# Down projection of a hybrid block: one low-part operation and one release per ordinary unit, in place of two

## The diff under test

In the down projection, for the ordinary units whose tokens' low parts were stored ahead (`stored_unit`), VectorE waits until both halves are rounded, makes the low parts of both by one operation of 2048 columns, and adds 2 to `lo_ready` at its end, where it made two operations of 1024 columns, each behind the rounding of its half and each adding 1. TensorE's code, ScalarE's and the loads are as they were.

```diff
             def stored_unit(unit):
 
-                for j in range(2):
-                    slot = (unit.place + j) % RING
-                    dve.wait_ge(hi_ready, unit.before + j + 1)
-                    rest(w_lo[:, slot, :], raw[:, unit.slot, j * HALF:(j + 1) * HALF], w_hi[:, slot, :]).then_inc(lo_ready, 1)
+                slot = unit.place % RING
+                dve.wait_ge(hi_ready, unit.before + 2)
+                rest(w_lo[:, slot:slot + 2, :], two(raw[:, unit.slot, :]), w_hi[:, slot:slot + 2, :]).then_inc(lo_ready, 2)
```

## What the kernel has to compute

```python
def conv_ffn(h, w_up, conv_w, w_down):
    s = h.shape[1]
    up = h @ w_up
    upp = jnp.pad(up, ((0, 0), (CONV_WIDTH - 1, 0), (0, 0)))
    conv = sum(upp[:, i:i + s] * conv_w[i] for i in range(CONV_WIDTH))
    gate, val = conv[..., :D_FF], conv[..., D_FF:]
    return (jax.nn.gelu(gate, approximate=True) * val) @ w_down
...
        h2 = rms_norm(x, ln_pre_ffn)
        x = x + rms_norm(conv_ffn(h2, w_up, conv_w, w_down), ln_post_ffn)
```

## Where the time went without the edit

| | before |
|---|---|
| median of 3 runs | 1572.8 us |
| profiled execution, its own time | 1572.27 us |
| span in the trace | 1570.5 us |
| TensorE (PE) busy over the span | 1561.6 us (99%) |
| VectorE (DVE) busy over the span | 1309.6 us (83%) |
| ScalarE (ACT) busy over the span | 860.6 us (55%) |
| 1460 to 1500 us: PE, DVE, ACT busy | 40.00, 39.23, 25.00 us of 40 |
| granted TensorE clock in that stretch | 1.00 |

### Its profile

One profiled execution on the slowest core, in us unless ns is written; L12 is line 12 of the kernel. 1 busy time (PEld: TensorE's weight loads), 2 busy tenths in 40 slices (PEclk: granted clock), 3 DMA queues, 4 the chain that ended last, 5 costly groups with the idle time before them and its releaser, 6 DMA issues.

```text
span 1570.5 us, 24823 instructions
## 1 busy us (share of the span) xinstructions
PE 1561.6 (99%) x8686; PEld 1353.9 (86%) x8686; DVE 1309.6 (83%) x1838; ACT 860.6 (55%) x1150; POOL 2.0 (0%) x12
## 2 busy tenths in 40 slices
PE   9999999999999999999999999999999999999998
PEld 7888888888888888888888888888888888888886
DVE  6566767687797798888888888888888999979997
ACT  6544544556565654444554445444444567666764
POOL 0000000000000000000000000000000000000000
PEclk9999999999999999999999999999999999999999
DMA  9896555556666567777677777777677688868884
GB/s 370 271 232 198 172 174 166 187 161 212 193 240 217 156 198 244 227 228 223 219 239 226 233 212 225 236 226 235 209 234 230 245 306 325 307 251 324 317 309 156
DMA packets 247477, 366.42 MB, mean 233 GB/s; under 512 B 6752, under 2 KB 211200, under 8 KB 246528
## 3 DMA queue, kind: packets, MB, share of 16 engines
q1 hardware_dynamic: 243728, 360.70, 69.5%
q10 hardware_dynamic: 3696, 5.00, 1.4%
HBM read 339.20 MB, written 26.48 MB: 233 GB/s over the span
## 4 chain that ended last, share of the span: by engine, by line
PE 98%; DMA 1%; SPq 0%; DVE 0%; ACT 0%; issue 0%; DVEq 0%
PE ps L1702 44%; PE ps L1706 23%; PE ps L1795 15%; PE ps L2010 10%; PE ps L1845 2%; PE ps L1808 1%; PE ps L1717 1%; DMA raw<-in_w_in_dram 1%; PE ps L1722 0%; PE ps L1933 0%; PE ps L1919 0%; PE ps L1953 0%; PE ps L1959 0%; PE ps L2080 0%; SPq L400 0%; DVE arena L1678 0%
## 5 line engine op out<-in xcount | busy, mean ns | idle before, releaser
L1702 PE MATMUL ps<-actT,w_hi 128*128 128x512 f32 x3072 | 715.0, 389 | 0.0
L535 ACT ACTIVATE w_hi<-raw 128x1024 fp32r<-128x1024 f32 x420 | 432.6, 1055 | 476.8 <-PE ps L1706 233.1
L1702 PEld LDWEIGHTS ps<-actT,w_hi 128*128 128x128 f32 x3072 | 569.4, 188 | 112.2 <-issue 0.2
L990 DVE TENSOR_TENSOR w_lo<-raw,w_hi 128x1024 fp32r<-128x1024 f32 x422 | 506.3, 1222 | 159.3 <-ACT w_hi L535 157.6
L1706 PEld LDWEIGHTS ps<-actT,w_lo 128*128 128x128 f32 x3072 | 372.1, 188 | 9.5 <-issue 1.0
L1706 PE MATMUL ps<-actT,w_lo 128*128 128x256 f32 x3072 | 377.3, 279 | 0.0
L1795 PE MATMUL ps<-w_hi,xs 128*128 128x512 f32 x672 | 184.0, 389 | 0.0
L1795 PEld LDWEIGHTS ps<-w_hi,xs 128*128 128x128 f32 x672 | 126.0, 188 | 26.4 <-issue 0.3
L2010 PE MATMUL ps<-actT,s_parts 128*128 128x512 f32 x480 | 125.0, 390 | 0.0
L2010 PEld LDWEIGHTS ps<-actT,s_parts 128*128 128x128 f32 x480 | 89.3, 188 | 20.1 <-DVE actT L1331 1.9
L1556 DVE SCALAR_TENSOR_TENSOR arena<-arena,convw 128x256 f32<-128x256 f32 x256 | 106.6, 477 | 0.0
(11 more groups left out here) (194 smaller groups left out, 1012.2 us busy)
## 6 DMA issues: line engine op xcount, KB each, us to landing
raw<-in_w_up_dram SPq DMA_DIRECT2D x128, 1024.0 KB, 6.1
raw<-in_w_down_dram SPq DMA_DIRECT2D x64, 1024.0 KB, 6.5
raw<-in_w_in_dram SPq DMA_DIRECT2D x58, 1024.0 KB, 5.2
token_forms<-xs SPq DMA_DIRECT2D x30, 768.0 KB, 7.8
s_parts<-token_forms SPq DMA_DIRECT2D x32, 704.0 KB, 4.7
raw<-in_w_o_dram SPq DMA_DIRECT2D x16, 1024.0 KB, 5.3
raw<-in_w_a_out_dram SPq DMA_DIRECT2D x8, 1024.0 KB, 5.2
raw<-in_w_b_out_dram SPq DMA_DIRECT2D x8, 1024.0 KB, 5.3
```

The costliest lines, as they stand in the source:

```text
L535: act.activation(w_hi[:, h % RING, :], raw[:, h // 2, h % 2 * HALF:(h % 2 + 1) * HALF], ACT.Copy)\
L990: dve.tensor_tensor(lo, raw[:, h // 2, h % 2 * HALF:(h % 2 + 1) * HALF], w_hi[:, h % RING, :].bitcast(F32), ALU.subtract).then_inc(lo_read ...
L1702: return pe.matmul(ps[:, bank + c, :], w_hi[:, h % RING, at:at + P], actT[:, k, :, :].rearrange("p a s -> p (a s)"), start=start, stop=stop)
```

## Expected

The prediction took TensorE to bound the down projection; ten waits of 1.5 us behind pairs of sevens, 15 us in all, with nothing added elsewhere, gave 1588 us, range 1584 to 1592.

## Timing with the edit

Change in run time: +1.2%.

The kernel with the change takes 1591.02 us (median of five runs, 1589.83 to 1591.2) against 1572.8 us: a ratio of 1.0115 with a 95% interval of 1.0104 to 1.0126, 18.2 us more.

The account below looks back on a forecast made before the run.

Parts of the forecast that it names:

- That TensorE bounds the stage and gains nothing from a shorter VectorE: Down projection: TensorE busy all 40 us, VectorE 39.23; the change helps only if TensorE waits for VectorE, which it hardly does.
- The length of the operation: VectorE's merged operation of 2048 columns: about 2280 ns, an estimate, against 2350 for a pair of 1024 columns.
- The wait behind a pair: Ordinary unit behind two sevens: TensorE waits about 1.5 us for the later release, each time, ten times, 15 us.
- That VectorE's lost time isn't the bound: VectorE's new idle time of 1.2 us is less than TensorE's delay, so the following unit adds nothing.
- That no wait comes at the sweeps' ends: At the sweeps' ends ordinary units follow each other and leave enough time; no cost was counted.
- The strongest case for no loss: ScalarE's chain held by VectorE's lateness, not TensorE; lead comes back after the first wait; 1573 us; within 0.2%: 0.03.

## Review

### Why the prediction was right, and the step of it that failed

The main cause is a release that comes too late for TensorE, behind each of the ten pairs of "sevens". (An ordinary unit is 24 products, each half of them behind the release of its low part; a seven is 21, made from parts that ScalarE and VectorE prepare.) When TensorE has ended the first seven of the pair, ScalarE does the last rounding for the second (L821); then ScalarE rounds the ordinary unit's two halves, then VectorE subtracts; TensorE has the products of one seven to do meanwhile. With the change it starts the ordinary unit 6.11 us after the start of L821 and not 4.53, and five units take 26.91 us and not 25.20. Ten times 1.71 us are 17.1 of the 18.2 us. With the change left out for those ten units alone, the kernel took 1573.87 us, against 1591.02 with it everywhere and 1572.8 before.

The forecast was 15 us more, the measured time 18.2 more. The 3.2 us between them are three terms, each worked out below: about 0.8 from the size of the ten waits, 1.2 from slower products behind them, and 1.2 from a wait at the turn of the sweeps that was put at nothing. The last is a step that failed; the other two are sizes.

**That TensorE bounds the stage and gains nothing from a shorter VectorE: right.** VectorE lost 25 instructions and the stage got no faster. Behind a single seven, the long operation ended at 1475.97 and TensorE came at 1477.68.

**The length of the operation: right.** It was put at 2280 ns; the 25 of them take 2287 ns in the mean. The Trainium skill, "VectorE: DVE Perf Modes", in the section on the TRN2 errata, has (N+151)/0.96 ns for a float32 addition of two tensors, 2291 ns for 2048 columns; the trace agrees for this subtraction.

**The wait behind a pair, forecast at 1.5 us and to come back each time: right in kind, a little short.** The start moved by 1.58 us: the forecast let VectorE start at the moment the rounding ends and put 0.2 us between its end and TensorE's first product; the trace has 0.10 and 0.14. And the unit behind the wait took 1472.76 - 1467.20 = 5.56 us to the next unit's first product instead of 5.44, which the sum hadn't counted. It does come back each time: the stretches of 26.92 and 26.91 us are alike. The delay adds up as follows. Before the change the first half's low part was there at 1478.14, and a first product at 1479.10 needs it some 0.14 us earlier, so about 0.82 us of lead was there to use. The longer operation adds 1.07 us of delay (2.29 - 1.22), the wait for the second rounding 1.32 (VectorE starts 3.67 us after L821 and not 2.35); together 2.39, less 0.82 of lead, is 1.57 lost. With the rounding moved ahead, so that only the longer operation was left, the start moved by 0.21 us and the kernel took 1576.92 us. With two short operations as before and only the release moved to the end of the second, a delay of about 1.3 us, the start moved by 0.53 us, five units took 25.85 us and the kernel 1580.11. So a delay of either size alone costs little, since the lead covers much of it, and the two together cost 1.58 us, where 0.21 and 0.53 make 0.74.

**That VectorE's lost time isn't the bound: right for this change.** In the 26.92 us it is busy 24.62, so 2.3 us of it are idle. With two operations as before and only the release moved, VectorE waits for no rounding, and the kernel lost 7.3 us all the same. But the margin is small: with two operations behind the rounding of both halves, the kernel took 1577.94 us and VectorE was then itself the bound, busy 24.47 us and waiting 1 us in 25.77, with TensorE waiting inside the sevens.

**That no wait comes at the sweeps' ends, since ordinary units follow each other there and leave enough time: wrong, and this is the step that failed.** At the second unit of the second sweep (unit 1), an ordinary one, VectorE first makes the block sums of unit 2, which wait for a transfer that lands at 1408.25; unit 1's low parts come behind them. Before, the first half's came 1.22 us after VectorE began on them and TensorE lost 0.2 us; after, both came at 2.29 us and it lost 1.2 us more. The term was put at nothing without a row of the turn of the sweeps, and the steady pattern doesn't show it. It is small beside the whole, and with the ten units taken out of the change the trace has this one wait left, 1.5 us; its size moves with the transfer.

The strongest case for no loss was that ScalarE's chain hangs on VectorE's lateness and the lead comes back. It doesn't: the chain's L821 starts on TensorE's end of the first seven in both traces ("0.32 <-PE"), so TensorE's own delay moves it along, and five units take 26.92 and then 26.91 us.

### What to carry to other kernels

Merging two operations saves a fixed part of one (here 1.22 x 2 - 2.29 = 0.15 us) and delays the first half's consumer by the wait for the second input and by the second half's work. Work out, at the tightest place of the pattern, when the consumer needs the first half, and subtract that lead once from the sum of all delays; then follow the places where the pattern turns separately. The Trainium skill, "Perfetto Trace Analysis", section "Optimizing Scalar/DVE Operations", says that grouping can help throughput when an engine is saturated, and that where ScalarE or VectorE is not saturated but causes bubbles on other engines, breaking up instructions may let work finish sooner. Here VectorE was nearly saturated (24.65 of 25.21 us), TensorE was the bound, and the merge lost 1.71 us in each such stretch: the bubbles it made on TensorE decided, not how busy VectorE was.

### What the runs showed of the hardware that was not expected

After a wait TensorE's products take a little longer at first, though the granted clock of the stretch is 1.00. The kernel after, from the first product behind the wait:

```profile
1467.20 0.70 PE L1794 MATMUL ps<-w_hi,xs 128*128 128x512 f32 x2 [1.42 <-DVE w_lo L1331]
...
1467.73 0.63 PE L1794 MATMUL ps<-w_lo,xs 128*128 128x512 f32 x2
...
1468.20 1.08 PE L1794 MATMUL ps<-w_hi,xs 128*128 128x512 f32 x4
```

The first two take 0.53 us until the next starts, the second two 0.47, against 0.45 for two before the change (1479.10 to 1479.55). The 24 products of the unit take 0.12 us more in all. It doesn't grow with the wait: with ScalarE rounding the ordinary unit's halves earlier, where TensorE's start moved by only 0.21 us, the unit took 1462.74 - 1457.17 = 5.57 us. In both traces the weight load of the first product starts only 0.03 us ahead of it (1467.17 and 1467.20; 1457.14 and 1457.17), where it started 0.23 us ahead without a wait (1478.87 and 1479.10). That may be part of it; no run tries it.

One of the waits behind a pair was 1.78 us where the others were 1.42: VectorE started 0.4 us later than the rounding's end allows (1518.95, with the second half rounded from 1517.45 for 1.04 us). It came once in the trace, and its cause stays open.
